# A Conformer and RWKV-7 inference step on eight cores: a new order of the RWKV loop, and four loads or weights moved

## The chip, the cores and the metric

The kernel runs on the 8 NeuronCores of one Trainium2 chip, the same program on each. Core c takes prompt c of eight and 16 of the 128 decoding sequences; the cores exchange nothing. The metric is the device time of the slowest core in microseconds (us).

## What is computed

Two layers on 16 meta rows and 2048 prompt rows of width 1024, and on one row of each decoding sequence (reference, shortened):

```python
h = h + conformer_conv(rmsnorm(h))      # w_pw1 (1024x2048), GLU, 31 causal taps per channel, LayerNorm, SiLU, w_pw2
h = h + square(relu(rmsnorm(h) @ w_in[0])) @ w_out[0]          # 1024 -> 4096 -> 1024
h = h + rwkv7(rmsnorm(h))
h = h + square(relu(rmsnorm(h) @ w_in[1])) @ w_out[1]
y = rmsnorm(h)
# rwkv7, per head of 64 and per token t:
#   sa = -S @ kk_t ; S = S * w_t + sa (x) (kk_t * a_t) + v_t (x) k_t ; y_t = S @ r_t
#   out = (groupnorm(y) + (r . k . r_k) * v) * gate @ w_o
```

The outputs are y and the new states of convolution, token shift and S.

## The kernel before

**Tiling.** Channels lie on the 128 partitions (eight tiles of 128), tokens along the free dimension. The 2112 columns are worked in three groups of 704 (two tiles of 352). Each group goes through `load` (rows of x come by DMA into `xrow`, PE transposes them, ACT and DVE copy them out of PSUM), `conv`, `mlp(g, 0)`, `rwkv`, `mlp(g, 1)` and `final` (transposes back, `yrow`, store).

**Order of work.** Every engine has its own program, written out by hand; engines meet only in semaphores. `Seq` is a semaphore with a list of step names: `step` counts one up, `at(i, name)` is the count after that step of round i. So the names in a `Seq` have to stand in the order in which the engine issues them.

**The RWKV loop** (L821 on PE, L1265 on ACT, L1828 on DVE) works in chunks of 64 tokens, 11 a group. Its steps have three prefixes. a_ steps make the gates and keys of a chunk: small products `w2`, `a2`, `g2`, the projections `k`, `v`, `r` (64 matmuls each, L597), `ks` and `ki` (norm of the key, L658 and L672), `vt`, `bon`; on ACT the exponentials, on DVE the scan `cs` (L1624) and the elementwise products. b_ steps build the chunk's triangular matrices (`N`, `NT`, `Aak`, `Arb`, `Ark`: 16 blocks of 64x64 each, L548, masked by DVE) and invert one by five rounds of squaring: `M` and `MT` on PE, each copied out by ACT (L1049), and `R`, added up by DVE (L1563) until `RF`. c_ steps carry the state from chunk to chunk: `W`, `U`, `S` on PE, `Wb`, `Ub` on ACT, `Sa`, `Sm` on DVE, `Sbf` on ACT, which the next `W` reads; then the group norm `Y`, `ctr`, `var`, `gl`, `gr`, `z0` to `z3`. `run` leaves out chunks below 0 or above 10. Before, iteration i runs a and b of chunk i, `b_R` 5 and c of chunk i - 1, except that c_W and c_Wb belong to chunk i.

**The convolution's loop** (L465, L984, L1381): for each of eight channel tiles j PE runs `pw1` (32 matmuls, L435) and `taps` of tile j - 1 (31 taps, 62 matmuls, L449) against diagonal matrices `dg` that DVE writes (`diag`, L1373); ACT takes the sigmoid (L992), DVE the gate (L1405). `diag(g, j + 2)` first waits for the taps of tile j, whose buffer it takes.

**Weights and rows.** GpSimd's queue loads the weights (`conv_weights`, `mlp_weights`): `w_in` in eight pieces through three slots, `w_out` in eight pieces `wo` in A1. SP's queue loads the rows of x, stores y, and moves the small states. `load` on SP (L2040) has two row buffers; the first row tile of a group waits for the last transpose of `final`, each further one for the transposes of the tile two before.

Of the kernel before, what the change touches and what calls it, by code (L numbers as in the profile page):

```python
# [6 lines left out]
F32 = mybir.dt.float32  # L7
# [80 lines left out]
def build():  # L88
# [71 lines left out]
    ar = Arena(A2)  # L160
    xrow = [ar.take([128, 1024], F32) for _ in range(2)]
# [24 lines left out]
    sctmp = ar.take([128, 8, 480], F32)  # L186
    srow = [ar.take([128, 1024], F32) for _ in range(2)]
    red = ar.take([128, 8, 16], F32)
    prow = Arena(A1, 65536).take([128, 1024], F32)
# [79 lines left out]
    XF = sem("dma_first_rows"); XIN = [sem("dma_x%d" % i) for i in range(2)]  # L269
# [30 lines left out]
    PE1 = seq("pe_a", ["w2", "a2", "k", "v", "ks", "g2", "r", "ki", "vt", "bon"])  # L300
    ACT1 = seq("act_a", ["ea", "eb", "ew", "aa", "ab", "k32", "ksq", "e1", "a32", "pc", "e2", "vT", "gT", "kl", "ki", "vtok"])
    DVE1 = seq("dve_a", ["cs", "u1", "u2", "k2", "kmax", "kt", "rt", "kk", "b", "at", "bt", "rk", "bonv", "bon"])
# [11 lines left out]
    PE2 = seq("pe_b", ["NT", "N", "T", "Arb", "Aak", "Ark", "MT1", "M1", "MT2", "R1", "M2", "MT3", "M3", "R2", "MT4", "R3", "M4", "MT5", "R4", "R5"])  # L314
    ACT2 = seq("act_b", ["tok", "MT1", "M1", "MT2", "M2", "MT3", "M3", "M4", "MT4", "MT5"])
    DVE2 = seq("dve_b", ["N", "NT", "Arb", "Aak", "Ark", "R0", "R1", "R2", "R3", "R4", "RF"])
    PE3 = seq("pe_c", ["W", "U", "S", "Y", "ctr", "var"])
    ACT3 = seq("act_c", ["Wb", "Ub", "yT", "Sbf", "sq", "gl", "gr"])
# [3 lines left out]
    DVEF = seq("dve_first", ["hn", "xx", "kt", "rt", "at", "bt", "f0", "f1", "f2", "f3", "f4", "f5"])  # L322
# [66 lines left out]
    def tensor_program(pe):  # L389
        w = Gate(pe)  # L390

        def load(g):
            for ri, (src, nr, dc) in enumerate(rows_of(g)):
                r = g * NROW + ri
                if src == "first":
                    w.wait_ge(XF, 48)
                else:
                    w.wait_ge(XIN[r % 2], xin_at(r))
# [3 lines left out]
                for h in range(2):  # L402
# [3 lines left out]
                    for kk in range(4):  # L406
                        k = h * 4 + kk
                        ins = pe.transpose(out=ps[b][:, kk * 128:kk * 128 + nr], in_=xrow[r % 2][0:nr, k * 128:(k + 1) * 128],
                                           identity=identf[0:nr, 0:nr])
# [274 lines left out]
        def b_flip(g, i):  # L684
# [5 lines left out]
            if c == 0:  # L690
                w.wait_ge(*DVEF.at(0, "bt"))
# [8 lines left out]
        def b_N(g, i):  # L700
# [4 lines left out]
            if c == 0:  # L705
                w.wait_ge(*DVEF.at(0, "bt"))
            blocks(4, [(kbt(c)[1], xk[:, :, cols(i)])]).then_inc(*PE2.step(c, "N"))

        def b_NT(g, i):
# [4 lines left out]
            if c == 0:  # L714
                w.wait_ge(*DVEF.at(0, "bt"))
            blocks(5, [(xk[:, :, cols(i)], kbt(c)[1])]).then_inc(*PE2.step(c, "NT"))

        def b_Aak(g, i):
# [4 lines left out]
            if c == 0:  # L723
                w.wait_ge(*DVEF.at(0, "bt"))
            blocks(3, [(kbt(c)[0], xk[:, :, cols(i)])]).then_inc(*PE2.step(c, "Aak"))

        def b_Arb(g, i):
# [4 lines left out]
            if c == 0:  # L732
                w.wait_ge(*DVEF.at(0, "bt"))
            blocks(4, [(kbt(c)[1], xr[:, :, cols(i)])]).then_inc(*PE2.step(c, "Arb"))

        def b_Ark(g, i):
# [4 lines left out]
            if c == 0:  # L741
                w.wait_ge(*DVEF.at(0, "bt"))
# [78 lines left out]
        def rwkv(g):  # L821
            front(g)
            for i in range(NCH + 1):
                run(a_w2, g, i)
                run(b_R, g, i - 1, 5)
                run(a_a2, g, i)
                run(a_k, g, i)
                run(c_U, g, i - 1)
                run(a_v, g, i)
                run(a_ks, g, i)  # L830
                run(c_S, g, i - 1)
                run(a_g2, g, i)
                run(a_r, g, i)
                run(a_ki, g, i)
                run(a_vt, g, i)
                run(c_Y, g, i - 1)
                run(c_ctr, g, i - 1)
                run(b_NT, g, i)
                run(b_N, g, i)
                run(b_flip, g, i)  # L840
                run(c_var, g, i - 1)
                run(b_Arb, g, i)
                run(a_bon, g, i)
                run(b_Aak, g, i)
                run(b_Ark, g, i)
                run(b_MT, g, i, 1)
                run(b_M, g, i, 1)
                run(c_W, g, i)
                run(b_MT, g, i, 2)
                run(b_R, g, i, 1)  # L850
                run(b_M, g, i, 2)
                run(b_MT, g, i, 3)
                run(b_M, g, i, 3)
                run(b_R, g, i, 2)
                run(b_MT, g, i, 4)
                run(b_R, g, i, 3)
                run(b_M, g, i, 4)
                run(b_MT, g, i, 5)
                run(b_R, g, i, 4)
# [69 lines left out]

    def xin_at(r):  # L930
        return 16 * sum(1 for q in range(1, r + 1) if q % 2 == r % 2)

    def scalar_program(act):
# [330 lines left out]
        def rwkv(g):  # L1265
# [3 lines left out]
            for i in range(NCH + 1):  # L1269
                run(a_ea, g, i)  # L1270
                run(a_eb, g, i)
                run(a_ew, g, i)
                run(a_aa, g, i)
                run(a_ab, g, i)
                run(a_k32, g, i)
                run(a_ksq, g, i)
# [4 lines left out]
                run(c_Ub, g, i - 1)  # L1281
                run(a_vT, g, i)
                run(a_gT, g, i)
# [3 lines left out]
                run(c_yT, g, i - 1)  # L1287
                run(c_Sbf, g, i - 1)
                run(c_sq, g, i - 1)
                run(b_tok, g, i)  # L1290
                run(c_gl, g, i - 1)
                run(c_gr, g, i - 1)
                run(b_MT, g, i, 1)
                run(b_M, g, i, 1)
                run(c_Wb, g, i)
                run(b_MT, g, i, 2)
                run(b_M, g, i, 2)
                run(b_MT, g, i, 3)
                run(b_M, g, i, 3)
                run(b_M, g, i, 4)  # L1300
# [907 lines left out]
```

## Time and profile before

| what | us |
|---|---|
| median of 3 runs | 3216.08 |
| lowest, highest | 3141.51, 3270.47 |
| the profiled execution | 3153.69 |
| its span (core 4) | 3152.1 |
| spans of the eight cores | 3090.8 to 3152.1 |
| busy: PE, DVE, ACT | 2482.1, 1542.8, 1087.6 |

The profile is of core 4, the slowest. PE's busy time counts a matmul until its modelled end; PEclk or the clock column is the granted TensorE clock as a share of 2.4 GHz, so 0.5 is 1.2 GHz. "Idle before" is what the engine stood still ahead of a group, and the name behind the arrow is what ended that. DMA share is the mean busy share of 16 DMA engines. A row of a stretch gives its bounds and length, then the busy time (and instructions) of PE, of its weight loads, of DVE, ACT and POOL, the clock, the DMA share and GB/s.

### The profile page before, as it was taken

How to read it: one execution, taken by the hardware profiler on the slowest of the kernel's cores; microseconds unless marked ns; L12 is line 12 of the kernel's file. 1: busy time of each engine (PE TensorE's matmuls, PEld its weight loads, DVE VectorE, ACT ScalarE, POOL GpSimd, SP SyncE). 2: the span in 40 equal slices, each digit the busy share in tenths (PEclk: the TensorE clock that was granted, in tenths of full speed). 3: DMA queues.
4: the chain of work that ended last, by engine and by line, in shares of the span. 5: the costliest groups of instructions: out<-in, count | busy, mean ns of one | idle time of the engine just before them, and what ended most of it. 6: DMA issues, size and time to landing. Idle time of an engine off the chain costs nothing.

```text
span 3152.1 us, 80529 instructions; the slowest of 8 cores (3090.8 to 3152.1 us)
## 1 busy us (share of the span) xinstructions
PE 2482.1 (79%) x34259; PEld 1768.9 (56%) x34292; DVE 1542.8 (49%) x2794; ACT 1087.6 (35%) x1879; POOL 130.7 (4%) x170
## 2 busy tenths in 40 slices
PE   4877795777779958799577777986879958777798
PEld 2544463676746645466376764654546537666465
DVE  3344206666644643475766664323354176666332
ACT  2133204555533021430455552212143135555221
POOL 0001000000010000000000000000000000000000
PEclk9988787778769979999778777997989968877799
DMA  9218608000078255260700016625425170002641
GB/s 115 30 28 112 103 1 122 3 3 3 3 126 121 61 135 89 34 107 30 121 3 3 3 33 109 103 37 119 67 43 80 8 114 4 3 3 50 104 68 37
DMA packets 147640, 184.40 MB, mean 59 GB/s; under 512 B 19446, under 2 KB 100598, under 8 KB 147255
## 3 DMA queue, kind: packets, MB, share of 16 engines
q0 software_dynamic: 129216, 147.86, 31.1%
q1 hardware_dynamic: 18071, 31.39, 4.2%
q8 instruction: 276, 4.52, 0.6%
q14 instruction: 77, 0.63, 0.1%
HBM read 313.45 MB, written 15.73 MB: 104 GB/s over the span
## 4 chain that ended last, share of the span: by engine, by line
PE 65%; DVE 9%; DMA 9%; issue 8%; ACT 8%; SPq 1%; DVEq 0%; ACTq 0%; POOL 0%; POOLq 0%
PE ps L528 15%; PE ps L517 12%; PE ps L548 9%; PE ps L597 7%; PE ps L449 7%; DMA ring<-w_in 4%; ACT A L1049 4%; PE ps L435 3%; PE ps L810 2%; PE ps L876 2%; DVE A L1563 2%; PE ps L672 2%; DVE A L1364 2%; PE ps L501 1%; DVE A L1606 1%
## 5 line engine op out<-in xcount | busy, mean ns | idle before, releaser
L548 PE MATMUL ps<-A 64*64 64x64 bf16 x12144 | 353.2, 208 | 183.1 <-ACT A L1049 104.6
L528 PE MATMUL ps<-A 128*128 128x352 bf16 (+1 forms) x3072 | 477.1, 320 | 0.0
L548 PEld LDWEIGHTS ps<-A 64*64 64x64 bf16 x12144 | 312.3, 123 | 252.3 <-issue 246.3
L517 PE MATMUL ps<-A,ring 128*128 128x352 bf16 (+1 forms) x2304 | 378.1, 329 | 51.4 <-DMA ring<-w_in 32.8
L528 PEld LDWEIGHTS ps<-A 128*128 128x128 bf16 x3072 | 306.2, 100 | 169.7
L1463 DVE TENSOR_TENSOR A<-ps,A 128x352 bf16<-128x352 f32 (+1 forms) x384 | 201.9, 526 | 294.2 <-ACT A L1039 291.8
L517 PEld LDWEIGHTS ps<-A,ring 128*128 128x128 bf16 x2304 | 233.9, 102 | 194.4 <-issue 58.8
L1049 ACT ACTIVATE A<-ps 128x512 bf16<-128x512 f32 (+1 forms) x429 | 245.8, 596 | 228.6 <-PE ps L548 144.3
L1039 ACT ACTIVATE A<-ps 128x352 f32<-128x352 f32 (+1 forms) x384 | 178.7, 465 | 373.7 <-DVE A L1463 239.2
L597 PE MATMUL ps<-A 128*128 128x64 bf16 x6336 | 251.2, 209 | 32.7 <-ACT A L1141 32.4
L597 PEld LDWEIGHTS ps<-A 128*128 128x128 bf16 x6336 | 241.5, 109 | 36.0 <-issue 35.7
L949 ACT ACTIVATE A<-hT 128x1408 bf16<-128x1408 f32 (+1 forms) x60 | 79.1, 1371 | 466.6 <-DVE hT L1469 389.4
L449 PE MATMUL ps<-A 128*128 128x352 bf16 x1488 | 227.7, 313 | 0.2 <-ACT A L969 0.2
L1563 DVE TENSOR_TENSOR A<-ps,A 128x512 bf16<-128x512 f32 x231 | 159.2, 689 | 126.7 <-PE ps L548 119.5
L1469 DVE TENSOR_TENSOR hT<-ps,hT 128x352 f32<-128x352 f32 x96 | 50.5, 526 | 335.8 <-PE ps L528 335.7
L1373 DVE TENSOR_TENSOR A<-identb,cT 128x3968 bf16<-128x3968 bf16 x24 | 103.0, 4290 | 222.2 <-PE ps L449 222.2
L449 PEld LDWEIGHTS ps<-A 128*128 128x128 bf16 x1488 | 145.1, 98 | 80.1 <-issue 0.4
L435 PE MATMUL ps<-A,ring 128*128 128x352 bf16 x768 | 137.9, 339 | 61.1 <-DVE A L1405 33.2
L1563 DVE TENSOR_TENSOR A<-A 128x512 f32<-128x512 f32 (+2 forms) x256 | 170.0, 668 | 13.4 <-DVE A L1563 1.4
L435 PEld LDWEIGHTS ps<-A,ring 128*128 128x128 bf16 x768 | 78.5, 105 | 117.0 <-issue 70.6
L517 PE MATMUL ps<-A 128*128 128x352 bf16 (+1 forms) x768 | 118.5, 316 | 10.6 <-DMA A<-w_in 10.6
L1364 DVE SCALAR_TENSOR_TENSOR A<-hT,cT,A 128x352 bf16<-128x352 f32 (+3 forms) x192 | 96.5, 580 | 46.5 <-ACT A L957 46.5
(219 smaller groups left out, 2827.2 us busy)
## 6 DMA issues: line engine op xcount, KB each, us to landing
A<-w_out POOLq DMA_DIRECT2D x48, 1024.0 KB, 20.4
ring<-w_in POOLq DMA_DIRECT2D x36, 1024.0 KB, 10.1
ring<-w_pw POOLq DMA_DIRECT2D x24, 512.0 KB, 7.5
A<-w_in POOLq DMA_DIRECT2D x12, 1024.0 KB, 11.6
A<-xp SPq DMA_DIRECT2D x15, 512.0 KB, 4.3
y_p<-A SPq DMA_DIRECT2D x15, 512.0 KB, 2.8
ring<-w_pw POOLq DMA_DIRECT2D x6, 1024.0 KB, 9.2
A<-w_r POOLq DMA_DIRECT2D x3, 2048.0 KB, 24.1
```

The lines of the kernel that those rows point to most:

```text
L435: ins = pe.matmul(ps[ba + half][:, 0:TW], lhsT=W[:, k, half * 256 + (j % 2) * 128:half * 256 + (j % 2) * 128 + 128], rhs=hnb[:, k, tile(t) ...
L449: ins = pe.matmul(ps[6 + t][:, 0:TW], lhsT=dg[j % 2][:, tap, :], rhs=gluj[j % 2][:, t * TW + tap:t * TW + tap + TW], start=(tap == 0), sto ...
L517: ins = pe.matmul(ps[n % 8][:, 0:width(g, l, t)], lhsT=W[:, k, (f % 4) * 128:(f % 4) * 128 + 128], rhs=mhn[:, k, tw(g, l, t)], start=(k == ...
L528: ins = pe.matmul(ps[n % 8][:, 0:width(g, l, t)], lhsT=wo[:, f, o * 128:(o + 1) * 128], rhs=hid[:, f, tw(g, l, t)], start=(f == 0), stop=( ...
L548: ins = pe.matmul(ps[b][q, j * 64:(j + 1) * 64], lhsT=L[q, j, :], rhs=Rr[q, j, :], start=(pi == 0), stop=(pi == len(pairs) - 1))
L597: ins = pe.matmul(ps[b][:, o * 64:(o + 1) * 64], lhsT=Wt[:, k, o * 128:(o + 1) * 128], rhs=x[:, k, cols(i)], start=(k == 0), stop=(k == 7))
L1039: act.activation(out=rl[n % 2][:, 0:width(g, l, t)], in_=ps[n % 8][:, 0:width(g, l, t)], func=AF.Relu).then_inc(*ACTM.step(r * 64 + n, "n"))
L1049: return act.activation(out=out, in_=v3(ps[b][:], k), func=AF.Copy)
L1364: ins = dve.scalar_tensor_tensor(out=dst[:, k, cl], in0=hT[:, k, cl], scalar=cv(grow, k), in1=nrsb[t][:, 0:nw(n, t)], op0=ALU.mult, op1=AL ...
L1373: dve.tensor_tensor(out=dg[j % 2], in0=identb[:].unsqueeze(1).to_broadcast([128, 31, 128]), in1=cT[:, j, R_WDW:R_WDW + 31].unsqueeze(2).to ...
L1463: dve.tensor_tensor(out=hid[:, f, tw(g, l, t)], in0=ps[n % 8][:, 0:width(g, l, t)], in1=rl[n % 2][:, 0:width(g, l, t)], op=ALU.mult).then_ ...
L1563: return dve.tensor_tensor(out=out, in0=in0, in1=in1, op=op)
```

## The change

1. **RWKV loop.** The three lists are rewritten and now hold three chunks: iteration i runs a of chunk i, b up to `R` 3 (DVE: `R` 3 and, later, 4) of chunk i - 1, and the rest of b and c of chunk i - 2. The loop has 13 iterations instead of 12. The `Seq` lists follow. Step bodies are the same but for chunk 0's last mask, which the PE steps now await by another name.
2. **Convolution.** `diag(g, 1)` no longer stands ahead of the loop; tile j is followed by `diag(g, j + 1)` instead of `diag(g, j + 2)`.
3. **Rows of x.** Six row buffers in A1 (where pieces 3 to 5 of `wo` lie) instead of two in A2. All rows of a group are issued at once, for g > 0 after the last output matmul of `mlp(g - 1, 1)` and ahead of the stores of `final(g - 1)`.
4. **w_out of the first MLP.** In group 0 pieces 3 to 7 are issued during the convolution, and one piece each ahead of `w_in` pieces 4 to 6, instead of two each ahead of `w_in` pieces 3 to 6. The sample convolution's product is taken in place, which frees the room.

The diff, cut to its core:

```diff
     ar = Arena(A2)
-    xrow = [ar.take([128, 1024], F32) for _ in range(2)]
+    ar = Arena(A1, 3 * 8192)
+    xrow = [ar.take([128, 1024], F32) for _ in range(NROW)]
...
         def rwkv(g):                      # tensor_program
             front(g)
-            for i in range(NCH + 1):
+            for i in range(NCH + 2):
+                run(b_MT, g, i - 2, 4)
                 run(a_w2, g, i)
-                run(b_R, g, i - 1, 5)
+                run(b_M, g, i - 2, 4)
+                run(a_k, g, i)
+                run(b_R, g, i - 2, 4)
+                run(b_MT, g, i - 2, 5)
+                run(c_W, g, i - 2)
                 run(a_a2, g, i)
-                run(a_k, g, i)
-                run(c_U, g, i - 1)
+                run(b_R, g, i - 2, 5)
+                run(b_N, g, i - 1)
+                run(b_flip, g, i - 1)
+                run(a_r, g, i)
+                run(b_Aak, g, i - 1)
+                run(c_U, g, i - 2)
+                run(b_NT, g, i - 1)
+                run(b_Arb, g, i - 1)
                 run(a_v, g, i)
+                run(c_S, g, i - 2)
+                run(b_M, g, i - 1, 1)
+                run(b_Ark, g, i - 1)
+                run(b_MT, g, i - 1, 1)
                 run(a_ks, g, i)
-                run(c_S, g, i - 1)
+                run(c_Y, g, i - 2)
+                run(b_M, g, i - 1, 2)
+                run(b_MT, g, i - 1, 2)
+                run(b_R, g, i - 1, 1)
+                run(a_vt, g, i)
                 run(a_g2, g, i)
+                run(c_ctr, g, i - 2)
+                run(b_MT, g, i - 1, 3)
+                run(b_R, g, i - 1, 2)
+                run(b_M, g, i - 1, 3)
+                run(a_bon, g, i)
+                run(a_ki, g, i)
+                run(c_var, g, i - 2)
+                run(b_R, g, i - 1, 3)
...
         def conv(g):                      # vector_program
             diag(g, 0)
             norm(g * 5, R_NMIX, hnb)
-            diag(g, 1)
             for j in range(8):
...
-                if j < 6:
-                    diag(g, j + 2)
+                if j < 7:
+                    diag(g, j + 1)
...
         def conv_weights(g):              # gpsimd_program
-                if g > 0 and q >= 1:
-                    if q == 1:
+                if q >= 1:
+                    if g > 0 and q == 1:
                         w.wait_ge(*PEO.at(2 * g * 16 - 1, "n"))
                     for x in ((), (0, 1, 2), (3, 4, 5), (6, 7))[q]:
-                        wout_load(g, 0, x)
+                        if x == 3:
+                            w.wait_ge(*PEL.at(g * NROW + NROW - 1, "t1"))
+                        if g > 0 or x >= 3:
+                            wout_load(g, 0, x)
...
             for q in range(3, 8):
-                if g == 0 and l == 0 and q < 7:
-                    wout_load(g, l, 2 * (q - 3))
-                    wout_load(g, l, 2 * (q - 3) + 1)
+                if g == 0 and l == 0 and 4 <= q < 7:
+                    wout_load(g, l, q - 4)
...
         def load(g):                      # sync_program
-                if ri == 0:
-                    w.wait_ge(*PEZ.at(out_base[g] - 1, "t1"))
-                elif r >= 2:
-                    w.wait_ge(*PEL.at(r - 2, "t1"))
-                sp.dma_start(out=xrow[r % 2][0:nr, :], in_=xp[src:src + nr, :]).then_inc(XIN[r % 2], 16)
+                if g > 0:
+                    w.wait_ge(*PEO.at(g * 32 - 1, "n"))
+                sp.dma_start(out=xrow[ri][0:nr, :], in_=xp[src:src + nr, :]).then_inc(XIN[ri], 16)
...
+        load(0)
         for g in range(NGRP):
-            load(g)
...
+            if g < NGRP - 1:
+                load(g + 1)
             final(g)
```

The new lists of ACT and DVE, in the order of one iteration (the number behind a b_ step is its round; a of chunk i, the others as marked):

```
ACT: ea, MT5 (i-2), eb, ew, Wb (i-2), tok (i-1), ksq, aa, k32, Ub (i-2), ab, e1, a32, pc, e2, M1 (i-1), MT1 (i-1), vT,
     yT (i-2), M2 (i-1), MT2 (i-1), kl, ki, vtok, gT, sq (i-2), MT3 (i-1), M3 (i-1), gl, gr (i-2), MT4, M4 (i-1), Sbf (i-2)
DVE: cs, Aak, NT, Arb, R0 (i-1), rt, u1, Sa (i-2), Ark (i-1), u2, kmax, k2, R1 (i-1), rk, kt, R2 (i-1), bonv, Sm (i-2),
     kk, R3 (i-1), b, z0 (i-2), bt, at, R4 (i-1), z1 (i-2), bon, RF (i-1), z2 (i-2), N (i), z3 (i-2)
```

## Rows read from the trace of the kernel before

**Rows 1.** Stretches of core 4: length, busy us, clock, DMA share, GB/s.

```profile
262.00:387.00 125.00, 90.20 (x512) 54.18 (x513) 39.30 (x76) 29.25 (x63) 11.30 (x14) 0.80 0.86 124
...
1106.00:1150.00 44.00, 17.93 (x88) 15.71 (x88) 15.84 (x27) 8.48 (x14) 0.00 (x0) 0.61 0.76 199
...
1340.00:1421.00 81.00, 79.56 (x514) 51.08 (x515) 57.87 (x108) 29.27 (x63) 5.26 (x6) 0.96 0.63 104
...
2116.00:2162.00 46.00, 20.20 (x104) 16.79 (x104) 16.75 (x29) 9.13 (x16) 0.00 (x0) 0.61 0.69 185
```

**Rows 2.** The same columns, the three passes of the RWKV loop.

```profile
537.20:908.00 370.80, 277.66 (x8039) 244.49 (x8047) 226.92 (x429) 201.22 (x368) 4.47 (x6) 0.78 0.13 23
...
1551.00:1917.00 366.00, 273.70 (x8031) 241.64 (x8039) 224.59 (x419) 199.72 (x365) 4.46 (x6) 0.79 0.12 22
...
2569.00:2933.00 364.00, 271.61 (x8033) 240.06 (x8045) 224.26 (x418) 198.58 (x364) 4.67 (x7) 0.79 0.14 24
```

**Rows 3.** PE's waits in the second pass: us in total, times, longest.

```profile
PE ps L548 <- ACT A L1049: 34.9, 41, 1.3
...
PE ps L548 <- issue: 6.8, 5, 2.3
```

**Rows 4.** PE in time, one chunk: start, us, group, [idle before <-releaser].

```profile
1761.45 0.94 PE L548 MATMUL ps<-A 64*64 64x64 bf16 x48 [0.33 <-ACT A L1049]
...
1767.32 1.07 PE L548 MATMUL ps<-A 64*64 64x64 bf16 x32 [1.32 <-ACT A L1049]
...
1770.39 3.60 PE L597 MATMUL ps<-A 128*128 128x64 bf16 x64
```

**Rows 5.** Groups of like instructions in the second pass: busy us, mean ns.

```profile
L1049 ACT ACTIVATE A<-ps 128x512 bf16<-128x512 f32 x132 | 75.3, 596 | 59.1 <-PE ps L548 46.6 <-PE ps L591 8.3 <-PE ps L597 3.4
L1563 DVE TENSOR_TENSOR A<-ps,A 128x512 bf16<-128x512 f32 x77 | 53.1, 689 | 41.1 <-PE ps L548 38.4 <-PE ps L597 2.5
```

**Rows 6.** PE in time: projection v of the second pass's first and last chunk.

```profile
1556.53 2.03 PE L597 MATMUL ps<-A 128*128 128x64 bf16 x64 [1.44 <-ACT A L1141]
...
1871.20 2.03 PE L597 MATMUL ps<-A 128*128 128x64 bf16 x64 [0.96 <-ACT A L1141]
```

**Rows 7.** One period of the convolution's loop, PE, then DVE.

```profile
1187.85 9.44 PE L449 MATMUL ps<-A 128*128 128x352 bf16 x62
1197.13 2.55 PE L435 MATMUL ps<-A,ring 128*128 128x352 bf16 x16
1202.41 2.55 PE L435 MATMUL ps<-A,ring 128*128 128x352 bf16 x16 [2.73 <-DVE A L1405]
...
1197.40 4.29 DVE L1373 TENSOR_TENSOR A<-identb,cT 128x3968 bf16<-128x3968 bf16 x1 [11.30 <-PE ps L449]
```

**Rows 8.** A period of that loop in the first group, columns of rows 1.

```profile
113.86:132.84 18.98, 15.88 (x94) 9.66 (x95) 6.98 (x10) 2.22 (x5) 1.75 (x2) 0.89 0.46 55
```

**Rows 9.** PE's waits for w_in in the first MLP, 262 to 387.

```profile
PE ps L517 <- DMA ring<-w_in: 22.9, 3, 10.1
```

**Rows 10.** SP's DMA issues and PE between first and second group.

```profile
1111.50 0.33 SPq L2075 DMA_DIRECT2D A<-swkv  x1
...
1128.09 15.62 SPq L2053 DMA_DIRECT2D A<-xp  x6
...
1133.22 3.65 PE L408 MATMUL ps<-identf,A 128*128 128x128 f32 x16 [16.12 <-DMA A<-xp]
```

**Rows 11.** SP and PE at the start of the kernel.

```profile
26.37 4.61 SPq L2120 DMA_DIRECT2D bias_rows<-bhl  x4
...
40.99 1.94 PE L408 MATMUL ps<-identf,A 128*128 128x128 f32 x8 [10.66 <-DMA A<-xp]
...
69.41 1.94 PE L461 MATMUL ps<-identf,A 128*128 128x128 f32 x8 [7.67 <-DMA A<-sconv]
```

**Rows 12.** Core 0, then core 4, in the output half of the first MLP.

```profile
387.00:479.00 92.00, 81.68 (x546) 52.99 (x543) 15.70 (x30) 9.77 (x12) 7.81 (x10) 0.96 0.14 16
...
387.00:479.00 92.00, 92.00 (x511) 55.44 (x510) 8.51 (x17) 3.11 (x3) 0.00 (x0) 0.81 0.00 1
```

More of the change, by code:

```diff
@@ L185, in build @@
     scT = ar.take([128, 8, 480], F32)
-    sctmp = ar.take([128, 8, 480], F32)
     srow = [ar.take([128, 1024], F32) for _ in range(2)]
     red = ar.take([128, 8, 16], F32)
+    assert ar.off <= 3 * 8192
     prow = Arena(A1, 65536).take([128, 1024], F32)
@@ L268, in build @@
     VEC = sem("dma_vecs")
-    XF = sem("dma_first_rows"); XIN = [sem("dma_x%d" % i) for i in range(2)]
+    XF = sem("dma_first_rows"); XIN = [sem("dma_x%d" % i) for i in range(NROW)]
     PEL = seq("pe_load", ["t0", "t1"]); ACTL = seq("act_load", ["e"]); DVEL = seq("dve_load", ["e"])
@@ L397, in load @@
                 else:
-                    w.wait_ge(XIN[r % 2], xin_at(r))
+                    w.wait_ge(XIN[ri], 16 * (g if ri == 0 else g + 1))
                 if ri == 0 and g > 0:
@@ L840, in rwkv @@
[L840 to L854, printed above, removed]
@@ L1268, in rwkv @@
                 w.wait_ge(O_SHS, 16)
-            for i in range(NCH + 1):
+            for i in range(NCH + 2):
                 run(a_ea, g, i)
+                run(b_MT, g, i - 2, 5)
                 run(a_eb, g, i)
                 run(a_ew, g, i)
+                run(c_Wb, g, i - 2)
+                run(b_tok, g, i - 1)
+                run(a_ksq, g, i)
                 run(a_aa, g, i)
+                run(a_k32, g, i)
+                run(c_Ub, g, i - 2)
                 run(a_ab, g, i)
-                run(a_k32, g, i)
-                run(a_ksq, g, i)
                 run(a_e1, g, i)
@@ L1280, in rwkv @@
                 run(a_e2, g, i)
-                run(c_Ub, g, i - 1)
+                run(b_M, g, i - 1, 1)
+                run(b_MT, g, i - 1, 1)
                 run(a_vT, g, i)
-                run(a_gT, g, i)
+                run(c_yT, g, i - 2)
+                run(b_M, g, i - 1, 2)
+                run(b_MT, g, i - 1, 2)
                 run(a_kl, g, i)
@@ L1286, in rwkv @@
                 run(a_vtok, g, i)
[L1287 to L1300, printed above, removed]
-                run(b_MT, g, i, 4)
-                run(b_MT, g, i, 5)
+                run(a_gT, g, i)
+                run(c_sq, g, i - 2)
+                run(b_MT, g, i - 1, 3)
+                run(b_M, g, i - 1, 3)
+                run(c_gl, g, i - 2)
+                run(c_gr, g, i - 2)
+                run(b_MT, g, i - 1, 4)
+                run(b_M, g, i - 1, 4)
+                run(c_Sbf, g, i - 2)
         def sample():
```

106 lines of the change are left out of this document (46 added, 60 removed).

## The prediction, made before the changed kernel was run

> **What bounds the kernel now.** I read the busy times by stretch first, then PE's waits and PE's order in time within the stretches that the change touches, then the queues of GpSimd and SP. The three passes of the RWKV loop take 370.8, 366.0 and 364.0 us, 1100.8 of 3152.1 [rows 2]. In the second, PE is busy for 273.7 us of 366, DVE for 224.6, ACT for 199.7, at a granted clock of 0.79: no engine is full. PE's longest item of waiting is on ACT's copies out of PSUM, 34.9 us [rows 3]: the rounds of squaring hand a block from PE to ACT and back, and PE's list has little else between them. Rows 4 show it: 48 block matmuls in 0.94 us, then idle up to 1.32 us, and after that stretch projection k runs in 3.60 us where v takes 2.03 [rows 4, 6], the half against the full of the two clock levels. The loop is thus bound by the latency of one chunk's chain. From v of the first to v of the last chunk it is 1871.2 - 1556.5 = 314.7 us, 31.5 a chunk [rows 6].
>
> Elsewhere the profile shows four gaps. In each period of the convolution's loop PE idles 2.73 us for the gate, because DVE, which has idled 11.30 us for the taps to end, first writes a diagonal matrix in 4.29 us [rows 7]. The first group's MLP input half lasts 125 us where the second group's lasts 81, PE waiting for w_in while the DMA engines are busy for 0.86 of the time [rows 1, 9]. Between groups PE stands 16.12 us for rows of x [rows 10], and at the start 10.66 us for rows and 7.67 us for the sample's state [rows 11].
>
> **The RWKV loop.** No computation is added or removed; a third chunk comes into each iteration. What a period can't go below is the busiest engine: per chunk DVE 224.6 / 11 = 20.4 us, ACT 18.2, PE 24.9 at clock 0.79 [rows 2]. PE's figure holds time that shrinks at full clock; scaled whole by 0.79 it is 19.7. So the period has a floor of 20.4 us, set by DVE, if the clock stays high, and of 24.9 us, set by PE, if it doesn't.
>
> Does the new list reach the floor? The chain's handovers now have cover. Behind `M` 1 and `MT` 1 PE has `ks` and `Y` before `M` 2, behind round 2 it has `R` 1, `vt`, `g2` and `ctr` before `MT` 3, behind round 3 `bon`, `ki` and `var` before `MT` 4, behind round 4 projection k (1.9 us) before `MT` 5; only `R` 5 has no more than `W` and `a2` ahead of it. An ACT copy takes 0.60 us, a DVE product 0.69 [rows 5]; with half a microsecond for the block and its weights a handover is about 1.1 to 1.3 us, what the covers last. The state's chain (`W`, `Wb`, `U`, `Ub`, `S`, `Sa`, `Sm`, `Sbf`, next `W`) is four PE blocks of about 0.6 us and five copies or products, some 6 us, within one period of over 20. What stays are stalls put down to issue, 6.8 us in five places, the longest 2.3 [rows 3]: 0.6 us a chunk. With 0.5 us for places where the lists don't fit I take 21.5 us. The clock: PE's work would fill 19 of 21.5 us, 0.88. The convolution of the first group has 0.89 with PE busy for 15.88 of 18.98 us, 0.84 [rows 8], the MLP's input half 0.96 with 79.6 of 81 us [rows 1]. So I expect 0.9 or more, at which PE's 24.9 x 0.79 / 0.9 is 21.9 at most (the drain at each wait is counted in it), level with DVE's floor and the stalls.
>
> Per group: head, from the loop's start to the first v, 1556.5 + 2.0 - 1551 = 7.5; ten periods, 215; less 11 in the first two iterations, which lack the b and c steps (9 of PE's 19 us, then 2 or 3); tail from the last v to the end, 1917 - 1873.2 = 43.8, which is one chunk's latency and stays, as its chain has no company there in either order. Sum 255. The same terms for before are 7.5 + 314.7 + 43.8 = 366.0. Three passes make 765, and 5 for the copies for the samples in the first (370.8 against 366): 770, a gain of 1100.8 - 770 = 331. The other ends: at 24.9 a period the gain is 3 x 34 = 102 less, 229; at the floor of 20.4 it is 33 more, 364.
>
> **The convolution.** Afterwards `diag` of tile j + 1 starts when the taps of j - 1 end, while PE does 4.7 us of `pw1`; the gate of tile j + 1 follows 1.8 us later under 9.3 us of taps. PE's period is its own work, 2.4 + 2.4 + 9.3 = 14.0 us, and the cover of the diagonal (4.29 us of DVE in a period in which DVE is busy for 5.5) is the taps. Before, six tiles of eight have the wait: (16.94 - 14.0) x 6 = 17.6 us in each of groups 2 and 3 [rows 7], (18.98 - 14.0) x 6 = 29.9 in the first, whose clock of 0.89 goes with the gap [rows 8]. `diag(g, 1)` ahead of the first gate adds 0.4 each. Sum 66. Without the taps as cover, a diagonal would cost 4.3 us a tile, no more than now. The in-place product is one operation on the same shape: nothing.
>
> **w_out of the first MLP.** The input half's DMA carries 14 pieces of 1 MB; the change leaves 9, at 124 GB/s about 76 us, under 81. So it should run like the second group's: 125 - 81 = 44 us. What could be late next is w_in piece 6 behind w_out piece 2; I allow 10 us. The five pieces that move to the convolution sit on GpSimd's queue behind pw1's third quarter and ahead of its fourth, which PE reads two tiles (28 us) later; DMA there is at 0.46 [rows 8]. The added wait for the last row of x is over long before.
>
> **Rows of x.** Five waits for x in a row disappear, but two things keep part of them. In the first group change SP reaches the loads only after the sample's last state load, 1111.5 [rows 10], not at the MLP's end. And 3 MB of x then stand ahead of y's stores on SP's queue, beside 3 MB of w_out: `yrow` has two buffers, so `final` waits for a store before its third tile. The stretch 1106 to 1150 carries 8.8 MB at 199 GB/s [rows 1]; the change moves none of it away, it fills the holes (share 0.76). Of 44 and 46 us I take 38 each: 14. The ends are nothing (y's stores late by what x gains; DMA full) and 34, all of it hidden. On this the row shows 0.76 with both kinds of traffic in turn. The Trainium skill (DMA: Bandwidth & Descriptors, Issuing engines are not separate DMA queues) says that transfers started by different engines run on the same 16 DMA engines and interleave; by that alone x and w_out only trade places and the gain would be 10 rather than 14.
>
> At the start rows, then bias rows (4.61 us of issue, [rows 11]), then the sample's state follow without PE between; the last row tile comes some 12 us sooner, the state perhaps 5. Taps need both, so 5; ends 0 and 12.
>
> **Sum.** 331 + 66 + 44 + 14 + 5 = 460. The profiled execution took 3153.69 us (span 3152.1 and 1.6 around it): 3153.7 - 460 = 2694. The median shown, 3216.08, stands 2.0% above it, and the lowest run 0.4% below. Scaled so, 2694 is 2748 for a median of the same kind. Not knowing how the next runs fall, I forecast the middle, **2720 us**.
>
> **Rivals.** (1) *The clock stays at 0.79 in the loop.* For it: the weak stretches are block matmuls and `ki`, which the new list still has. Against: they no longer come with idle time. PE becomes the bound at 24.9 us; 2694 + 102 = 2796, or 2824 scaled half way. (2) *PE's issue becomes the bound.* The stalls put down to issue grow as 730 matmuls go by in 21 us instead of 31. Two more of 1.8 us in each of 33 chunks are 119 us: 2813, 2840 scaled. (3) *A power limit in the dense stretches.* In the first MLP's output half core 4 ran 92 us at 0.81 where core 0, as dense, had 0.96 [rows 12]. If all dense stages ran so: ten MLP halves of 78 us that now have full clock, 18 each, 180; convolution 3 x 26; loop PE-bound at 19.7 / 0.81 = 24.2, 80. That is 338: 3032. Against: it would have to take every core for the whole run, where the trace before shows it in one stage. The Trainium skill (TensorE: Matmul & The Clock Gate, Seeing it yourself) says that a die goes to 13/16 once three of its cores run dense matmuls; by that rule this is the case to expect, and rows 12 speak against it. (4) *Slower than before.* Each engine issues in order, so a step that misses its producer holds back every step behind it, of all three chunks. The place is `W` to `Sbf`: `W` is seventh on PE's list and needs `Sbf`, last on ACT's, which needs `Sm`, eighteenth on DVE's; if each of PE's 36 steps waits one handover (about 1.1 us) beside its work, a period is 40. It decides above 37.5: with 129 us gained elsewhere, 2% over 3153.7 needs loops of 431 us, (431 - 56) / 10. At 40 it is 3153.7 - 129 + 3 x 90 = 3295. The distances above speak against it. (5) *The rows of x gain nothing,* for the reasons above: 2708; within the forecast's own range.
>
> **Chances.** Forecast, with (5), 0.69, its own range 2640 to 2780; (1) 0.12; (2) 0.07; (3) 0.06; slower (4) 0.03; a loop period of 34 to 37, so no change, 0.03. The range takes in (1) and (2), the floor of 20.4 below, and leaves out (3), (4) and no change: 2630 to 2860. A measurement of this kernel tells about 2% from no change: faster 0.94, within 2% 0.03, slower 0.03.
>
> **What would show it.** Right: loop passes of 250 to 260 us with PE and DVE both busy over 85%, the clock there above 0.9, ACT's copies nearly gone from PE's waits; a convolution period of 14.0 us without a wait for L1405; 80 us in the first MLP's input half without a wait for w_in; PE's wait for x under 6 us. Wrong: loop passes over 285 us; there the clock (1), issue (2) or PE's wait for `Sbf` (4) would name the cause. The forecast fails most easily at the period of 21.5 us, where one microsecond is 30 us of the total.

## The result

Four runs of the changed kernel took 2871.18, 2872.45, 2888.33 and 3103.01 us, median **2880.39 us**, beside 3141.51 to 3270.47 (median 3189.35) for the kernel before in the same comparison. The ratio is **0.9128, 95% interval [0.9026, 0.923]**: faster by 8.7%.
The page of the profile after, of core 5, the slowest:

```profile
span 2869.4 us, 80811 instructions; the slowest of 8 cores (2812.9 to 2869.4 us)
PE 2368.1 (83%) x34292; PEld 1698.7 (59%) x34292; DVE 1517.3 (53%) x2794; ACT 1059.5 (37%) x1879; POOL 130.6 (5%) x170
q8 instruction: 276, 4.52, 0.6%
...
L548 PE MATMUL ps<-A 64*64 64x64 bf16 x12144 | 318.4, 201 | 73.8 <-issue 55.0
```

PE's idle time ahead of the block matmuls is down from 183.1 to 73.8 us on the pages, but what ended most of it is no longer ACT's copies: it is "issue", time in which PE waited for nothing that the profile shows. The three passes of the RWKV loop, columns as in [rows 2]:

```profile
477.60:782.90 305.30, 252.96 (x8041) 225.21 (x8037) 217.22 (x429) 191.86 (x368) 4.49 (x6) 0.87 0.17 29
1413.30:1714.70 301.40, 250.43 (x8034) 222.67 (x8029) 215.18 (x419) 190.02 (x365) 4.46 (x6) 0.86 0.17 29
2342.20:2645.40 303.20, 248.48 (x8032) 220.37 (x8028) 215.24 (x418) 188.89 (x364) 4.48 (x6) 0.87 0.20 35
```

They take 305, 301 and 303 us where the forecast had 255: PE is busy for 83% of them, DVE for 71%, and the clock is 0.87 where 0.79 stood before. PE's waits in the second pass, beside [rows 3] (us in total, times, longest):

```profile
PE ps L548 <- issue: 26.3, 26, 4.7
...
PE ps L548 <- ACT A L1046: 2.3, 3, 1.0
```

The wait for ACT's copies went from 34.9 us to 2.3 as forecast, issue from 6.8 us in 5 places to 26.3 in 26. In time it looks so (PE in the second pass, start, us, group, idle before):

```profile
1561.08 0.33 PE L556 MATMUL ps<-identb,A 64*64 64x64 bf16 x10
1562.33 0.28 PE L556 MATMUL ps<-identb,A 64*64 64x64 bf16 x6 [0.92 <-issue]
...
1574.76 0.96 PE L597 MATMUL ps<-A 128*128 128x64 bf16 x27
1576.16 1.24 PE L597 MATMUL ps<-A 128*128 128x64 bf16 x37 [0.44 <-issue]
1577.33 1.29 PE L548 MATMUL ps<-A 64*64 64x64 bf16 x64
1578.55 0.87 PE L597 MATMUL ps<-A 128*128 128x64 bf16 x24
1579.62 1.34 PE L597 MATMUL ps<-A 128*128 128x64 bf16 x40 [0.20 <-issue]
```

PE stops in the middle of an operation, after 10 of 16 transposes, after 27 of 64 matmuls of one projection and 24 of 64 of the next: no semaphore stands there. Between the last two stops lie 37 + 64 + 24 = 125 matmuls, 250 instructions with their weight loads.
The ledger by stage, from the times at which each stage's last step was done (core 4 before, core 5 after):

| stage | before | after | gain | forecast |
|---|---|---|---|---|
| three loop passes | 1101.7 | 913.2 | 188.5 | 331 |
| convolution, groups 2 and 3 | 287.8 | 252.4 | 35.4 | 35 |
| start and convolution, group 1 | 212 | 208 | 4 | 35 |
| first MLP's input half, group 1 | 131.4 | 94.4 | 37.0 | 44 |
| its output half | 92.4 | 76.4 | 16.0 | none |
| `final` and `load` between groups | 97.2 | 91.3 | 5.9 | 14 |
| all else | | | -4 | 0 |

### The profile page after: what moved, and what is told of

It is laid out like the page before. It is cut to its first block, busy times and chain, and to the rows that moved or that the text cites. A ratio compares the mean times of both kernels' runs of the same rounds, so it can differ in the third digit from the quotient of the medians.

```text
span 2869.4 us, 80811 instructions; the slowest of 8 cores (2812.9 to 2869.4 us)
## 1 busy us (share of the span) xinstructions
PE 2368.1 (83%) x34292; PEld 1698.7 (59%) x34292; DVE 1517.3 (53%) x2794; ACT 1059.5 (37%) x1879; POOL 130.6 (5%) x170
## 3 DMA queue, kind: packets, MB, share of 16 engines
q8 instruction: 276, 4.52, 0.6%
## 4 chain that ended last, share of the span: by engine, by line
PE 72%; DMA 8%; DVE 7%; issue 6%; ACT 4%; SPq 1%; POOL 0%; another core or an unknown queue 0%; DVEq 0%; ACTq 0%; POOLq 0%
PE ps L528 16%; PE ps L517 14%; PE ps L548 10%; PE ps L449 8%; PE ps L597 7%; PE ps L435 4%; DMA ring<-w_in 3%; PE ps L672 2%; PE ps L876 2%; DMA y_p<-A 2%; DMA A<-sconv 2%; DVE A L1361 2%; PE ps L501 1%; PE ps L810 1%; SPq L2116 1%
## 5 line engine op out<-in xcount | busy, mean ns | idle before, releaser
L528 PE MATMUL ps<-A 128*128 128x352 bf16 (+1 forms) x3072 | 461.0, 313 | 0.0
L517 PE MATMUL ps<-A,ring 128*128 128x352 bf16 (+1 forms) x2304 | 370.4, 325 | 37.3 <-DMA ring<-w_in 19.5
L528 PEld LDWEIGHTS ps<-A 128*128 128x128 bf16 x3072 | 300.6, 98 | 159.3
L548 PE MATMUL ps<-A 64*64 64x64 bf16 x12144 | 318.4, 201 | 73.8 <-issue 55.0
L548 PEld LDWEIGHTS ps<-A 64*64 64x64 bf16 x12144 | 283.3, 117 | 121.2 <-issue 114.6
L597 PE MATMUL ps<-A 128*128 128x64 bf16 x6336 | 235.6, 203 | 24.7 <-issue 15.3
L597 PEld LDWEIGHTS ps<-A 128*128 128x128 bf16 x6336 | 221.7, 105 | 31.6 <-issue 27.5
L449 PEld LDWEIGHTS ps<-A 128*128 128x128 bf16 x1488 | 144.4, 97 | 78.4 <-issue 0.4
L1370 DVE TENSOR_TENSOR A<-identb,cT 128x3968 bf16<-128x3968 bf16 x24 | 103.0, 4290 | 134.7 <-PE ps L449 134.7
L435 PE MATMUL ps<-A,ring 128*128 128x352 bf16 x768 | 126.7, 326 | 27.7 <-DMA ring<-w_pw 21.2
L517 PE MATMUL ps<-A 128*128 128x352 bf16 (+1 forms) x768 | 118.4, 316 | 4.4 <-DMA A<-w_in 4.4
L1361 DVE SCALAR_TENSOR_TENSOR A<-hT,cT,A 128x352 bf16<-128x352 f32 (+3 forms) x192 | 96.5, 579 | 46.9 <-ACT A L954 46.9
## 6 DMA issues: line engine op xcount, KB each, us to landing
A<-w_out POOLq DMA_DIRECT2D x48, 1024.0 KB, 24.4
```

The source lines that it names most:

```text
L435: ins = pe.matmul(ps[ba + half][:, 0:TW], lhsT=W[:, k, half * 256 + (j % 2) * 128:half * 256 + (j % 2) * 128 + 128], rhs=hnb[:, k, tile(t) ...
L449: ins = pe.matmul(ps[6 + t][:, 0:TW], lhsT=dg[j % 2][:, tap, :], rhs=gluj[j % 2][:, t * TW + tap:t * TW + tap + TW], start=(tap == 0), sto ...
L517: ins = pe.matmul(ps[n % 8][:, 0:width(g, l, t)], lhsT=W[:, k, (f % 4) * 128:(f % 4) * 128 + 128], rhs=mhn[:, k, tw(g, l, t)], start=(k == ...
L528: ins = pe.matmul(ps[n % 8][:, 0:width(g, l, t)], lhsT=wo[:, f, o * 128:(o + 1) * 128], rhs=hid[:, f, tw(g, l, t)], start=(f == 0), stop=( ...
L548: ins = pe.matmul(ps[b][q, j * 64:(j + 1) * 64], lhsT=L[q, j, :], rhs=Rr[q, j, :], start=(pi == 0), stop=(pi == len(pairs) - 1))
L597: ins = pe.matmul(ps[b][:, o * 64:(o + 1) * 64], lhsT=Wt[:, k, o * 128:(o + 1) * 128], rhs=x[:, k, cols(i)], start=(k == 0), stop=(k == 7))
```

## Experiments

I had three theories of the stops. A: PE's instruction stream arrives too slowly for this loop. B: each refill costs a fixed stop. C: the stops are a trace's name for something else, and clock or chains bind. The first three runs change how many instructions carry the same columns. Every second output tile of a projection, or every second block, repeats its neighbour's values, so these kernels don't compute the reference; their times are read for the loop.

**Wide projections, changed kernel.**

```diff
-            for o in range(8):
+            for o in range(0, 8, 2):
...
-  ins = pe.matmul(ps[b][:, o * 64:(o + 1) * 64], ..., rhs=x[:, k, cols(i)], ...)
+  ins = pe.matmul(ps[b][:, o * 64:(o + 2) * 64], ..., rhs=x[:, k, cols(i)].unsqueeze(1).to_broadcast([128, 2, T]), ...)
```

> The changed kernel, with the three projections k, v and r of each chunk done as 32 matmuls of 128 columns instead of 64 of 64 (every second output tile repeats its neighbour's values; the columns streamed are the same). PE's instructions per chunk fall from about 1,460 to 1,270. Theory A (PE's instruction stream is delivered at a bounded rate, 256 instructions per 4.1 us at best, and that sets the late periods of 23.6 us): the period falls to about 21 us, the passes from 303 to 270 to 280 us, the program by 70 to 90 us. Theory B (each refill of 256 instructions costs PE a fixed stop of some 0.7 us, whatever the rate): the passes fall by about 5 us each, the program by 15. Theory C (the stops are the tail of waits, and PE's work at a clock of 0.87 or the chains bind): nothing, within 0.5%.

Measured: lowest run 2805.99 us, 65 under the changed kernel's lowest (2871.18); passes 287.4, 277.8 and 287.5 us. The gain of 16 to 24 us a pass speaks for A and is far over B's 5, but it falls short of A's range: one pass of three lies in its 270 to 280, and the program was to lose 70 to 90 us.

**Wide projections and wide blocks, changed kernel.** `blocks` likewise takes `range(0, 8, 2)` and writes two blocks with one matmul.

> As the run with wide projections, and the 64 x 64 block products too are done as one matmul of 128 columns for two blocks (every second block repeats its neighbour). PE's instructions per chunk fall from about 1,460 to 840, the columns stay. Theory A (bounded rate of delivery): the stops put down to issue nearly vanish and the loop meets its next bound, PE's or DVE's own work: period 20 to 21.5 us, passes 245 to 265 us, program 120 to 170 us under the changed kernel's. Theory B (fixed stop per refill): 43% of 133 us of stops go, 57 us. Theory C (clock or chains): nothing.

Measured: lowest run 2752.01 us; its second pass, and PE's issue there:

```profile
1388.10:1639.80 251.70, 223.42 (x4600) 192.50 (x4597) 212.66 (x419) 190.38 (x365) 4.46 (x6) 0.91 0.20 35
```

```profile
PE ps L548 <- DVE A L1559: 6.4, 9, 1.2
...
PE ps L548 <- issue: 2.2, 10, 0.7
```

4,600 matmuls instead of 8,034 in the pass; 251.7 us instead of 301.4; 2.2 us of issue instead of 26.3; the clock 0.91. The passes are 251.1, 251.7 and 258.7, the late periods 20.0 to 21.6, the tail 44.4 to 46.1. That is nearly the loop I had forecast (period 21.5, tail 43.8, pass 255). The instruction queue carried 196 packets instead of 276; the 80 fewer hold 20,480 instructions, and 2 x 10,296 went from PE's list. DVE is busy for 85% of the pass and heads PE's waits: it is the next bound. B is out (it allowed 57 us over the three passes, and 148 came); C too, which allowed nothing. But wider matmuls can shorten a step in other ways than by its supply, so the next run has the same edit where stops are few.

**The same on the kernel before.**

> The kernel before with the same wide projections and wide block products. Its loop has 31.5 us per chunk for 1,460 instructions, so by theory A the supply isn't its bound: the passes lose only the 7 us of stops put down to issue and whatever the blocks themselves get shorter by, 364 to 371 becomes 345 to 362. If the passes fall as far as in the changed kernel (50 us or more), the number of instructions bound this loop too, and the theory of a hidden floor that only the new order meets is wrong.

Measured: lowest run 3084.73 us against 3153.63 for the kernel before; passes 341, 344 and 352, 12 to 29 us each off where the changed kernel loses 44 to 54. Its second pass:

```profile
1525.80:1869.80 344.00, 259.06 (x4601) 215.31 (x4601) 223.82 (x419) 197.62 (x365) 4.46 (x6) 0.82 0.12 19
```

One pass lies in the expected band (345 to 362), two just under it. The three lose 64 us together, where the waits put to issue are 20 in the kernel before; so fewer instructions help this loop by more than its stops. That each block of its chain is itself shorter is my reading, not shown. How much of the changed kernel's 148 us is of that kind no run separates; its waits put to issue are 103.

**The new loop order alone, on the kernel before** (the loop's lists on all three engines and the order of their semaphores, nothing else).

> The kernel before with the new order of the RWKV loop alone. If the parts are independent, its passes are those of the changed kernel, 306, 303 and 303 us, and the program is 3190 - 189 = 3000 us, 0.941 of the kernel before. If the other parts help or hurt the loop (by the clock, or by the DMAs that it finds running), the passes differ by more than 5 us.

Measured: lowest run 2950.07 us against 3153.63, 0.935. The passes, 312.3, 299.0 and 308.6 us, hold the slow supply as well:

```profile
1468.30:1767.30 299.00, 248.27 (x8035) 220.31 (x8030) 215.11 (x419) 190.26 (x365) 4.47 (x6) 0.87 0.17 28
```

They differ by 7, 2 and 5 us from the changed kernel's slowest core, at or over the 5 us that I had set as a limit, but its cores differ as much among themselves (core 1: 297, 295, 311). The loss against 255 belongs to the new order itself, not to the DMAs that the other parts moved.

**Everything but the loop.**

> The kernel before with every part of the change but the new order of the RWKV loop. If the parts add up, the loop's passes are those of the kernel before (371, 366, 364 us) and the program is about 96 us under it, 0.970: first group about 53 (input half 37, output half 16 if the low clock of one core there stays away), convolution of groups 2 and 3 some 35, between the groups 6. If the new loop's order changed the clock of the other stages, the sum differs by over 15 us.

Measured: lowest run 3086.41 us against 3141.71, 0.982: 55 us where I expected 96. The loop's passes stay in sum (364.7, 360.1, 374.1); the input half gains 34 us, the convolutions of groups 2 and 3 gain 36. Half of what is missing is in the first group: its taps end 20 us *later* than before (232 against 212), on the slowest core. They begin at 107.6 us, as late as in the changed kernel (104.6), and then last 124.5 us instead of 103.0, at a granted clock of 0.81. Four cores have this, 0, 1, 4 and 5; on the others the taps end at 206 to 213. Cores 1 and 2:

```profile
108.00:205.00 97.00, 97.00 (x539) 58.25 (x538) 33.59 (x42) 12.33 (x23) 5.58 (x7) 0.81 0.67 99
...
108.00:205.00 97.00, 97.00 (x651) 63.11 (x650) 46.36 (x67) 14.94 (x27) 5.02 (x6) 1.00 0.69 101
```

Loop alone and all else add up to 259 us by lowest runs, the whole change to 270; so far the parts are independent. That the taps begin 24 us later than before, here as in the changed kernel, became the next question.

**Bias rows behind the sample's state.** SP and PE at the start of the changed kernel, beside [rows 11]:

```profile
9.62 36.89 SPq L2116 DMA_DIRECT2D bias_rows<-bhl  x4
46.55 51.06 SPq L2063 DMA_DIRECT2D A<-sconv  x4
```

```profile
64.01 7.55 PE L435 MATMUL ps<-A,ring 128*128 128x352 bf16 x32 [21.17 <-DMA ring<-w_pw]
93.74 3.47 PE L461 MATMUL ps<-identf,A 128*128 128x128 f32 x16 [22.18 <-DMA A<-sconv]
```

The rows of x no longer pace SP, so the four stores of bias rows start at 9.6 us instead of 26.4, take 36.9 us of the queue instead of 4.6, and the state lands at 93.7 instead of 69.4.

> The changed kernel, with the four small stores of bias rows (4-byte elements) issued behind the loads of the sample's convolution state instead of ahead of them. Theory A: in the changed kernel these four stores, which now start 17 us earlier, beside w_pw1, take 36.9 us of SP's queue and hold back the state, which lands at 93.7 us instead of 69.4; with them behind, the state lands by 50 to 70 us, the first taps start 20 to 30 us earlier, and the first group's convolution (172.1 us from the load's end to the taps' end) falls to 142 to 152; the program loses 20 to 30 us. Theory B: the DMA engines are full at the start whatever the order (share 0.9 in slices up to 90 us), so the state lands within 8 us of 93.7 and nothing is gained.

(The elements have 2 bytes, not 4.) The edit moves the four `dma_start` of `bias_rows` from ahead of `sconv_io()` to behind the `cgs` stores. Lowest run 2869.74 us, no gain. On core 1 the state came as A says and the taps started at 46.9 us instead of 104.6, yet they ended at 205 as before. PE then stood here:

```profile
PE ps L435 <- DMA ring<-w_pw: 50.7, 2, 30.3
```

The stores had only moved on to the next transfers. A named the right culprit and the wrong victim; B had the right time for a reason that the next run excludes.

**Bias rows after the first MLP's input half.**

```diff
+                w.wait_ge(*PEM.at(63, "n"))
+                for x in range(2):
+                    for y in range(2):
+                        sp.dma_start(out=bias_rows[x, y]..., in_=bhl[:, x, y, :], ...).then_inc(BIAS, 16)
```

> The changed kernel, with the four stores of bias rows (1,024 elements of 2 bytes each) issued only when the first MLP's input half is done. With them behind the sample's state the taps started at 46.9 us instead of 104.6, but w_pw1 then stood 50.7 us. Theory A: these stores slow every transfer beside them, wherever they stand; out of the way, the state and w_pw1 both come in time, the taps start by 50 us and end by 160 to 170 instead of 208, and the program loses 35 to 50 us. Theory B: it is the first group's sum of bytes (x, state, w_pw1, w_out 3 to 7) that fills the engines; the taps still end after 195.

Measured: lowest run 2817.46 us, ratio 0.8973 [0.8908, 0.9037]. The taps start at 47.5 and end at 150.5 us instead of 208; no wait for w_pw is left. Two answers over the stretch 5 to 110 us, first the changed kernel, then this one:

```profile
DMA packets 9617, 8.60 MB, mean 82 GB/s; under 512 B 4372, under 2 KB 8468, under 8 KB 9583
...
ring<-w_pw POOLq DMA_DIRECT2D x6, 512.0 KB, 46.4
```

```profile
DMA packets 12925, 16.77 MB, mean 160 GB/s; under 512 B 415, under 2 KB 9165, under 8 KB 12886
...
ring<-w_pw POOLq DMA_DIRECT2D x8, 512.0 KB, 22.5
```

And where the stores are now, 295 to 393 us, with nothing else to move:

```profile
DMA packets 4165, 0.09 MB, mean 1 GB/s; under 512 B 4160, under 2 KB 4160, under 8 KB 4160
bias_rows<-bhl SPq DMA_DIRECT2D x4, 2.0 KB, 28.8
```

8 KB of bias go as 4,096 packets of 2 bytes. Alone they take 28.8 us to land; beside other traffic the core's rate is half of what it is without them. Of the 57 us, 26 were given back on this core, core 6: the output half of the first MLP ran at a clock of 0.81 again (92.4 us for 76.4), as on core 4 before [rows 12], and its input half took 104.7 us for 94.4, with 10.5 us of waits for `w_in`. Core 7 had the same clock there; on the other six the output half took 76 to 81 us.

**w_out 0 to 2 behind the last row of x.** Between groups 1 and 2 of the changed kernel, SP's queue and ACT's longest wait:

```profile
989.37 3.71 SPq L2049 DMA_DIRECT2D A<-xp  x6
993.23 24.82 SPq L2056 DMA_DIRECT2D y_p<-A  x5
```

```profile
ACT A L1322 <- DMA y_p<-A: 26.9, 3, 24.5
```

```diff
                     if g > 0 and q == 1:
                         w.wait_ge(*PEO.at(2 * g * 16 - 1, "n"))
+                        w.wait_ge(*PEL.at(g * NROW + NROW - 1, "t1"))
```

> The changed kernel, with w_out pieces 0 to 2 of groups 2 and 3 waiting for the transposes of the last row of x, so that x and y's stores have the DMA engines alone between the groups. Theory A: final's lengthening (40.8 and 35.6 us against 26.7 and 28.7 before) is y's stores queued behind x and sharing the engines with w_out; it falls to 28 to 31 us each, 12 to 20 us off the program, and the load stays at 7 to 8. Theory B: x ahead of y on SP's queue is enough to make it (3 MB at some 180 GB/s is 17 us by itself): final falls by less than 4 us each.

Measured: lowest run 2850.4 us, ratio 0.9056 [0.8953, 0.916]. `final` takes 23.7 us twice (40.8 and 35.6 in the changed kernel), less than before the change; ACT's wait for y's stores:

```profile
ACT A L1322 <- DMA y_p<-A: 9.8, 3, 7.2
```

A holds, with more than the 28 to 31 us that it allowed `final`: x ahead of y costs little, w_out beside both cost 29 us. The convolution behind it stays at 126. By lowest runs the program gained 21 us.

**w_out of the second MLP out of the loop's tail.**

> The changed kernel, with the six pieces of w_out of the second MLP loaded behind the last step of the RWKV loop, and behind the first two pieces of w_in. Theory A: the loop's tail from the last projection v to the end (61.9, 61.4, 57.0 us) is long because these 6 MB compete with PE's instruction fetches (stops of 2 to 4.8 us there); it falls to 48 to 52 us, and the second MLP's input half grows from 96 by up to 10. Theory B: the fetches are bounded by themselves, in the tail as in the loop; the tail stays within 3 us of 60.

The edit puts all six pieces behind `z3` of the last chunk and behind `w_in` 0 and 1. Measured: lowest run 2887.53 us, ratio 0.9173 [0.9069, 0.9278]. One stop of PE at the same matmul, changed kernel (core 5; on core 1 it is 3.91) and this one (core 1):

```profile
732.88 1.39 PE L548 MATMUL ps<-A 64*64 64x64 bf16 x45 [4.45 <-issue]
```

```profile
730.00 0.89 PE L548 MATMUL ps<-A 64*64 64x64 bf16 x45 [1.17 <-issue]
```

The tail falls to 45.8, 47.8 and 47.7 us from 58.7, 58.2 and 58.1 on the same core of the changed kernel: A holds, each refill takes longer beside 6 MB of w_out. But the input half grows from 87 to 94 us on that core to 115 to 120, with 21.9 us in one wait for `w_in`: more than my "up to 10". The net is a small loss, by the median over the cores (2867 and 2875 us in the two runs, 2845 to 2853 in the changed kernel's); by the slowest core it lies inside the changed kernel's own runs.

**w_out later in the first MLP.** Pieces 0 to 2 go behind `w_in` 5, 6 and 7.

> The changed kernel, with w_out pieces 0 to 2 of the first group's first MLP issued behind w_in pieces 5, 6 and 7 instead of ahead of 4, 5 and 6. If the wait for w_in of some 11 us that is left there comes from w_out standing ahead of it on the queue, the input half falls from 94.4 to 84 to 87 us, as in the other groups, and the output half stays at 76.4. If the queue's place doesn't matter (the DMA engines are full), it stays at 94 or the wait moves to the output half.

Measured: lowest run 2868.16 us; the input half 92.4 us, 2 less on its slowest core, with PE's wait for `w_in` at 3.8 us. The median of the eight cores falls from 94.6 to 88.6 us, four of them at 86.6 to 88.1, so the order on the queue was worth some 6 us where 7 to 10 were expected. On core 0, at 92.4, the stretch moves 116 GB/s with the DMA engines busy for 0.82; what holds the rest I leave open.

**Both mends, then both with the tail spread.** In the second, `w_out` 0 to 2 wait for `M2` and 3 to 5 for `R5` of the last chunk.

> The changed kernel with both mends: the bias rows' stores after the first MLP's input half, and w_out 0 to 2 of groups 2 and 3 behind the last row of x. If they are independent, 35 to 50 us for the first and 20 to 29 for the second: 2800 to 2825 us, ratio to the kernel before 0.88 to 0.895.

> As the kernel with both mends, and w_out 0 to 2 of the second MLP issued behind the second squaring of the last chunk, 3 to 5 behind its last block product, so that fewer transfers run beside the loop's tail. With all six behind the loop the tail fell by 13 us and the input half grew by 20. If there is a middle that gains, the tail falls by 5 to 8 and the input half grows by less than 3 (program 5 to 15 us under the kernel with both mends). If the 16 MB of the second MLP are bound by their rate, about 120 GB/s, whatever leaves the tail comes back in the input half: no gain or a loss of up to 20 us.

Measured: 2801.62 us lowest, ratio 0.890 [0.8844, 0.8955]; and **2767.03 us lowest, median 2777.27, ratio 0.881 [0.8763, 0.8858]**. The mends are independent (70 us by lowest runs; 54 and 21 alone). The spread takes 6 to 8 us off each tail (51.6 to 52.2), adds 1 to 4 us to each input half, and comes 35 us under the version without it by lowest runs, 21 by the profiled ones, where 5 to 15 were expected. Of the profiled cores' passes (298.0, 296.4, 299.8 against 306.1, 309.7, 307.2) 29 us are gone, 21 of them in the tails; the rest is no more than the spread of the periods between cores.

## Why the prediction missed

**The period of 21.5 us** is the step that failed. The sum gave issue 0.6 us a chunk, read as an amount from a loop of 31.5 us a chunk; it is a matter of rate. Over the three passes the waits put to issue went from 20 us in 15 places to 103 in 115, from 0.6 to 3.1 us a chunk. (The 133 us behind the expectations count each step from its release to its end, an estimate.) The last eight periods of a pass average 24.1 to 24.4 us, single ones 22 to 26, and v to v of a pass takes 234 instead of 204. That is 90 us of the shortfall. The floor was right: with 43% fewer instructions in a pass the late periods are 20.0 to 21.6, 20.5 on average, with DVE as the bound. That v to v is then 200, near the 204, is in part luck: the periods are 1 us shorter than 21.5, and the first two save 5 us where 11 were taken off. Rival (2) was what happened. Its two stops of 1.8 us a chunk, 119 us, were near in sum, though the stops are more and shorter; it had been given a chance of 0.07. The kernel before already showed it: there, too, no two refills of 256 instructions start less than 3.31 us apart (3.27 after, where the loop's median is 4.1; worked out from the packets' starts), while the run of 48 block matmuls in 0.94 us in [rows 4], 96 instructions, asks for 256 in 2.5 us.

**The tail of 43.8 us** was taken to stay "as its chain has no company there in either order". It measured 61.9, 61.4 and 57.0, 49 us more over the passes. The third chunk in an iteration puts most of a chunk's b and c steps behind the last v: 977 matmuls lie there in the second pass where 669 did, in a stretch with 6 MB of DMA, and the refills stretch. Either cause removed, fewer instructions or no DMA, gives 44 to 48. The sentence on the tail held the old list's tail to be the new one's, without counting what now stands behind v.

**The clock** was to be 0.9 or more and is 0.86 to 0.87; it rose with the stops gone (0.91), so here it followed the bound and didn't set it.

**The convolution.** The periods of groups 2 and 3 are right to the microsecond, 17.7 us a group for 18.0; one of them after, taps to taps, is 1076.48 - 1062.43 = 14.05 us without a wait for the gate:

```profile
1062.43 9.44 PE L449 MATMUL ps<-A 128*128 128x352 bf16 x62
1071.71 4.93 PE L435 MATMUL ps<-A,ring 128*128 128x352 bf16 x32
1076.48 3.75 PE L449 MATMUL ps<-A 128*128 128x352 bf16 x24
```

In the first group the same 14.05 holds, and 31 of the 35 us expected with the start are lost to **the start**: "the state perhaps 5" sooner was the failing term, it came 24 later. I had read the 4.61 us of issue for the bias rows [rows 11] as their price; it was the price with nothing beside them.

**w_out of the first MLP**: 37 of 44; less than the 10 us that I had allowed for lateness. The 16 us of the output half were in no term: they are core 4's clock of 0.81 [rows 12], which no core had there in the changed kernel (1.00 on all eight), and which came back on cores 6 and 7 in one of the mended kernels and on cores 0, 1, 4 and 5 in another. No run ties it to an edit, so as far as the runs show these 16 us are luck.

**Rows of x between groups**: 6 of 14. PE's wait for x is gone (`load` 7.6 us for 20.6) and `final` got 14 and 7 us longer, as the text feared; but the cause was w_out beside y's stores, not x ahead of them. On the Trainium skill's rule cited there (DMA: Bandwidth & Descriptors, Issuing engines are not separate DMA queues) the trace agrees: SP's stores and GpSimd's w_out took time from each other.

The other rivals fell: the clock didn't stay at 0.79; no dense stage ran at 0.81 on the profiled core after, though single stages of other runs did; no engine waited for `Sbf`.

In sum: 460 forecast, less 142 (loop), 31 (start), 7 and 8, plus 16, less 4 for all else, is 284; the spans, 3152.1 and 2869.4, differ by 283.

## What to carry to other kernels

When a reordering makes an engine denser, ask what its instruction stream needs: instructions per microsecond in its densest stretch, against the closest spacing of instruction packets that the trace shows; stops in the middle of an operation, named issue, are the sign, and fewer, wider instructions or less DMA beside them the cure. When a wait that paced a queue is taken away, everything behind it starts earlier and beside other traffic: list what that is, with the packet size of each transfer. A store that is scattered element by element is priced by its packets, and belongs where nobody waits for DMA.

## What the runs showed of the hardware

**Instruction refills.** 256 instructions a packet, packets never under 3.2 us apart on any core of either kernel, about 1 us long; where 730 matmuls were to go by in 21 us the waits came to 3.1 us a chunk, and beside 6 MB of weights to single stops of up to 4.7 us. The Trainium skill (Runtime: NRT & Kernel Launch, Instruction fetch mechanics) describes refills of 16 KiB, 256 instructions, whose cost is "mostly hidden"; the size agrees with the 16.4 KB here, and in the MLPs, where PE stands 0.0 us ahead of the 3,072 matmuls of the output halves, so does the rest, but in this loop the measurement decides: 103 us.

**Two-byte packets.** With 4,096 of them on the way 512 KB of w_pw land in 46.4 us instead of 22.5, and the rate over 105 us is 82 GB/s instead of 160.

**A clock of 0.81 in single stages, on some cores of a die.** In the run of everything but the loop cores 0, 1, 4 and 5 had it in the first group's taps, with 1.00 on the others, and in the run with wide projections and blocks cores 0 and 1 alone. In the last kernel four cores of eight had it in the first MLP's output half, two on each die, while the others, partly still in the input half, had 0.93 to 0.95:

```profile
300.00:385.00 85.00, 85.00 (x473) 51.23 (x471) 7.87 (x15) 2.65 (x2) 0.00 (x0) 0.81 0.21 1
...
300.00:385.00 85.00, 73.96 (x482) 47.45 (x480) 9.16 (x17) 5.64 (x5) 3.04 (x4) 0.94 0.23 2
```

These are cores 0 and 2. What decides which cores it takes, no run here shows.
